# Second layer's recurrence: the inverse kept together with its transpose, levels masked by a predicated copy

**Profile.** One profiled execution on the slowest core, in us unless ns is written; L12 is line 12 of the kernel. 1 busy time (PEld: TensorE's weight loads), 2 busy tenths in 40 slices (PEclk: granted clock), 3 DMA queues, 4 the chain that ended last, 5 costly groups with the idle time before them and its releaser, 6 DMA issues.

```text
span 1921.7 us, 42969 instructions
## 1 busy us (share of the span) xinstructions
PE 1759.2 (92%) x18617; PEld 1664.2 (87%) x18617; DVE 1017.3 (53%) x1463; ACT 766.2 (40%) x1025; POOL 175.8 (9%) x197
## 2 busy tenths in 40 slices
PE   7999878899999999998999877778799999999997
PEld 6999875899999999996988766765599999999997
DVE  4487775544433444456887646633744442444444
ACT  4353354354412222333465245532445531222243
POOL 1042550000000000110060000012010000000000
PEclk9999989899999999998999768877899999999998
DMA  4322241333332323321222200010144332233221
GB/s 129 89 67 56 56 111 32 99 111 87 96 91 66 87 87 104 109 68 34 67 66 79 56 3 4 4 36 14 28 99 122 87 98 79 76 87 100 87 67 58
DMA packets 234685, 139.03 MB, mean 72 GB/s; under 512 B 4720, under 2 KB 229360, under 8 KB 234544
## 3 DMA queue, kind: packets, MB, share of 16 engines
q1 hardware_dynamic: 226784, 116.73, 21.0%
q0 software_dynamic: 4880, 15.99, 3.3%
q10 hardware_dynamic: 2880, 4.21, 0.7%
HBM read 128.74 MB, written 8.16 MB: 71 GB/s over the span
## 4 chain that ended last, share of the span: by engine, by line
PE 79%; DVE 10%; ACT 5%; issue 3%; POOL 2%; DMA 1%; ACTq 0%; DVEq 0%; SPq 0%; POOLq 0%
PE ps L340 62%; PE ps L1870 2%; PE ps L2426 2%; PE ps L2420 1%; PE ps L1617 1%; ACT w_head L304 1%; DVE w_rest L309 1%; PE ps L1851 1%; POOL mix L973 1%; PE ps L1082 1%; PE ps L1158 1%; PE ps L2435 1%; PE ps L1889 1%; PE ps L2702 0%; POOL mix L974 0%
## 5 line engine op out<-in xcount | busy, mean ns | idle before, releaser
L340 PE MATMUL ps<-x_split,w_head 128*128 128x272 f32 (+1 forms) x5312 | 899.3, 292 | 24.7 <-DVE x_split L1407 8.6
L340 PEld LDWEIGHTS ps<-x_split,w_head 128*128 128x128 f32 x5312 | 763.3, 191 | 38.1 <-issue 27.6
L340 PE MATMUL ps<-x_split,w_rest 128*128 128x272 f32 (+1 forms) x2656 | 555.1, 291 | 0.0
L304 ACT ACTIVATE w_head<-w_raw 128x1024 fp32r<-128x1024 f32 (+1 forms) x205 | 227.1, 1108 | 583.3 <-PE ps L340 566.0
L340 PEld LDWEIGHTS ps<-x_split,w_rest 128*128 128x128 f32 x2656 | 420.7, 191 | 0.0
L309 DVE TENSOR_TENSOR w_rest<-w_raw,w_head 128x1024 fp32r<-128x1024 f32 (+1 forms) x205 | 268.0, 1307 | 173.5 <-ACT w_head L304 173.5
L340 PE MATMUL ps<-hidden_split,w_head 128*128 128x272 f32 x1408 | 233.2, 287 | 0.0
L340 PEld LDWEIGHTS ps<-hidden_split,w_head 128*128 128x128 f32 x1408 | 198.0, 188 | 0.0
L340 PE MATMUL ps<-hidden_split,w_rest 128*128 128x272 f32 x704 | 145.3, 287 | 0.0
L1448 DVE TENSOR_TENSOR hT<-hT,ps 128x544 f32<-128x544 f32 (+1 forms) x40 | 28.8, 721 | 161.2 <-PE ps L340 161.2
L340 PEld LDWEIGHTS ps<-hidden_split,w_rest 128*128 128x128 f32 x704 | 110.1, 188 | 0.0
(11 more groups left out here) (456 smaller groups left out, 2176.3 us busy)
## 6 DMA issues: line engine op xcount, KB each, us to landing
w_raw<-in_w_ffn_gate SPq DMA_DIRECT2D x44, 512.0 KB, 3.8
w_raw<-in_w_ffn_up SPq DMA_DIRECT2D x44, 512.0 KB, 3.8
w_raw<-in_w_ffn_down SPq DMA_DIRECT2D x32, 704.0 KB, 4.6
w_raw<-in_w_in_even SPq DMA_DIRECT2D x29, 512.0 KB, 3.9
w_raw<-in_w_ple_gate SPq DMA_DIRECT2D x16, 512.0 KB, 4.1
w_raw<-in_w_out_even SPq DMA_DIRECT2D x8, 512.0 KB, 4.1
w_raw<-in_rw_wr SPq DMA_DIRECT2D x8, 512.0 KB, 4.0
w_raw<-in_rw_wk SPq DMA_DIRECT2D x8, 512.0 KB, 3.9
```

The source lines that it names most:

```text
L304: act.activation(wh[:, s, 0:kt * P], raw[:, s, 0:kt * P], ACT.Copy).then_inc(head_ok[s], 1)
L340: mm = pe.matmul(ps[:, 2 * s + h, 0:half.stop - half.start], w[:, s, k * P:(k + 1) * P], x[:, k, half], start=first and k == 0, stop=k == ...
```

**Starting point.**

| What | Value |
|---|---|
| Median of 3 runs | 1924.35 us |
| Profiled execution, its own time | 1924.2 us |
| Its span in the profile | 1921.7 us |
| PE, DVE, ACT, POOL busy over the span | 1759.2, 1017.3, 766.2, 175.8 us |
| Recurrence with the samples | about 1085 to 1310 us of the span |
| 1085 to 1120 us: PE, DVE, ACT busy | 21.82, 19.99, 13.71 us, PE clock 0.50 |
| 1160 to 1200 us: PE, DVE, ACT busy | 29.63, 26.50, 21.55 us, PE clock 0.93 |
| 1200 to 1240 us: PE, DVE, ACT busy | 32.08, 26.51, 21.69 us, PE clock 0.85 |

**Computes.**

```python
def rwkv7_recurrence(r, log_w, k, v, kk, a, s0):
    # S_t = S_{t-1}(diag(w_t) - kk_t^T (kk_t*a_t)) + v_t^T k_t ;  o_t = S_t r_t
    def step(s, inp):
        r_t, lw_t, k_t, v_t, kk_t, a_t = inp
        s_kk = jnp.einsum('bhik,bhk->bhi', s, kk_t)
        s = (s * jnp.exp(lw_t)[:, :, None, :]
             - s_kk[..., :, None] * (kk_t * a_t)[..., None, :]
             + v_t[..., :, None] * k_t[..., None, :])
        return s, jnp.einsum('bhij,bhj->bhi', s, r_t)
    s_fin, o = lax.scan(step, s0, (r, log_w, k, v, kk, a))   # time leads
    return o, s_fin
```

**Modification.** The matrix now comes with its sign turned (the key factor is multiplied by -1), so that products are added or copied where they were subtracted. Five identity-filled tiles, `factors`, one for each level from 2 to 6, and a sixth, `first`, are filled once by GpSimd during the value projection and shared by all chunks. Part P multiplies the unmasked matrix with the even columns of the transposed inverse (32 columns of 64), and VectorE copies the masked elements of the product from PSUM into the level's identity tile (`level_factor`). Part X has two sets of 16 products: one gives the new rows of the inverse's transpose (left out at level 6), one the new columns of the inverse. ScalarE copies both out of PSUM, each 128 partitions by 256 columns. The subtraction, the transposes after the first, the masks of A and the row copies at each level are gone; the inverse stands on the partitions where it is used.

```diff
@@ pool_spread (GpSimd, value projection)
+            pool.wait_ge(*O2.dve.at("ones"))
+            pool.wait_ge(*O1.pe.at(f"nn{KT - 1}"))
+            for ap in (first, *factors):
+                mm = pool.tensor_copy(ap.rearrange("p (n t) -> p n t", t=CP), id64.unsqueeze(1).to_broadcast([P, 8, CP]))
+            mm.then_inc(*O2.pool.done("eye"))
@@ pe_stream
                 elif kind == "P":
-                    pe.wait_ge(*O2.dve.at(f"t{m}_{x}"))
+                    if x == 2:
+                        pe.wait_ge(*O2.act.at(f"aT{m}_0"))
+                        pe.wait_ge(*O2.dve.at(f"t{m}_2"))
+                    else:
+                        pe.wait_ge(*O2.act.at(f"X{m}_{x - 1}"))
                     for i, p, c in tile_heads:
-                        mm = pe.matmul(bank(c)[half(1 - p ^ c), i * CP:(i + 1) * CP], bTs[par][x % 2][half(1 - p), head_cols(c, i)],
-                                       xxs[par][half(1 - p), head_cols(c, i)], start=True, stop=True)
+                        r = half(1 - p)
+                        mm = pe.matmul(bank(c)[half(1 - p ^ c), i * CO:(i + 1) * CO], aTs[par][r, head_cols(c, i)],
+                                       even_columns(xxs[par][r, head_cols(c, i)], x), start=True, stop=True)
                 elif kind == "X":
-                    pe.wait_ge(*O2.act.at(f"P{m}_{x}"))
-                    for i, p, c in tile_heads:
-                        moving = xT2s[par][half(p), i * CP:(i + 1) * CP] if c else xTs[par][half(1 - p), head_cols(c, i)]
-                        mm = pe.matmul(bank(c)[half(1 - p), i * CO:(i + 1) * CO], pps[par][half(1 - p ^ c), head_cols(c, i)],
-                                       odd_columns(moving, x), start=True, stop=True)
+                    mm = pe_inverse(pe, m, x, bank)
...
+        def pe_inverse(pe, m, x, bank):
+            xT, w = xTs[m % 2], factor_of(x)
+            pe.wait_ge(*O2.dve.at(f"P{m}_{x}"))
+            if x == 2:
+                pe.wait_ge(*O2.act.at(f"y{m}"))
+            if x < LEVELSP:
+                for i, p, c in tile_heads:
+                    r = half(1 - p ^ c)
+                    pe.matmul(bank(c)[half(1 - p), 3 * P + i * CO:3 * P + (i + 1) * CO], xT[r, head_cols(c, i)],
+                              even_columns(w[r, head_cols(c, i)], x), start=True, stop=True)
+            for i in range(4):
+                for p, c in ((0, 0), (0, 1), (1, 1), (1, 0)):
+                    r = half(1 - p ^ c)
+                    at = P + P * c + i * CO
+                    mm = pe.matmul(bank(0)[r, at:at + CO], w[r, head_cols(c, i)],
+                                   odd_columns(xT[r, head_cols(c, i)], x), start=True, stop=True)
+            return mm
@@ act_stream and its helpers
-                elif m < SAMPLE and (kind == "P" or kind == "A"):
-                    other_rows(act, m, x - 1 if kind == "P" else LEVELSP)
+                if m < SAMPLE and kind == "X":
+                    act_inverse(act, m, x)
+                    if m < SAMPLE and kind == "aT":
+                        act.wait_ge(*O2.dve.at(f"Y{m}"))
...
+        def first_rows(act, m):
+            act.activation(xTs[m % 2][:, 0:256], first[:, 0:256], ACT.Copy)
             for p in range(2):
-                mm = act.activation(xT2s[m % 2][half(p), :], xTs[m % 2][half(1 - p), 256:512], ACT.Copy)
+                mm = act.activation(xTs[m % 2][half(p), 256:512], first[half(1 - p), 256:512], ACT.Copy)
+            mm.then_inc(*O2.act.done(f"y{m}"))
+
+        def act_inverse(act, m, x):
+            n = 1 << (x - 1)
+            act.wait_ge(*O2.pe.at(f"X{m}_{x}"))
+            parts = lambda ap: ap.rearrange("p (c x two s) -> p c x two s", c=2, two=2, s=n)
+            if x < LEVELSP:
+                rows = ps[:, bank_of(m, 0):bank_of(m, 0) + 2, 3 * P:4 * P].rearrange("p c (x s) -> p c x s", s=n)
+                act.activation(parts(xxs[m % 2])[:, :, :, 0, :], rows, ACT.Copy)
+            columns = ps[:, bank_of(m, 0), P:3 * P].rearrange("p (c x s) -> p c x s", c=2, s=n)
+            act.activation(parts(xTs[m % 2])[:, :, :, 1, :], columns, ACT.Copy).then_inc(*O2.act.done(f"X{m}_{x}"))
@@ first_inverse and the levels on VectorE
         def first_inverse(dve, m):
-            dve.tensor_tensor(view(bTs[par][1]), view(aTs[par]), lv[:, 0, :]..., ALU.mult)
-            dve.tensor_tensor(view(xTs[par]), one..., view(bTs[par][1]), ALU.subtract)
-            level_mask(dve, m, 2)
-            turned(dve, m, 2)
+            dve.wait_ge(*O2.pe.at(f"aT{m}_0"))
+            if m == 0:
+                dve.wait_ge(*O2.pool.at("eye"))
+            else:
+                dve.wait_ge(*O2.act.at(f"y{m - 1}"))
+                dve.wait_ge(*O2.dve.at(f"t{m - 1}_2"))
+            dve.copy_predicated(first.rearrange("p (c i t) -> p c i t", c=2, i=4),
+                                level_bits[:, 0:CP].unsqueeze(1).unsqueeze(1).to_broadcast([P, 2, 4, CP]),
+                                both(m, 256).rearrange("p c (i t) -> p c i t", i=4)).then_inc(*O2.dve.done(f"Y{m}"))
+            dve.wait_ge(*O2.dve.at(f"Y{m}"))
+            dve.transpose(xxs[m % 2], first).then_inc(*O2.dve.done(f"t{m}_2"))
+
+        def level_factor(dve, m, level):
+            n, at = 1 << (level - 1), CP + (level - 2) * CO
+            dve.wait_ge(*O2.pe.at(f"P{m}_{level}"))
+            if m:
+                dve.wait_ge(*O2.pe.at(f"X{m - 1}_{level}"))
+            out = even_columns(factor_of(level), level).rearrange("p (c i x) s -> p c i x s", c=2, i=4)
+            mask = level_bits[:, at:at + CO].rearrange("p (x s) -> p x s", s=n).unsqueeze(1).unsqueeze(1).to_broadcast(
+                [P, 2, 4, CO // n, n])
+            dve.copy_predicated(out, mask, both(m, P).rearrange("p c (i x s) -> p c i x s", i=4, s=n)).then_inc(
+                *O2.dve.done(f"P{m}_{level}"))
```

More of the change, by code:

```diff
@@ L129, in level_masks, with inverse_masks @@
     return masks
+def inverse_masks():
+    p, s = np.arange(P)[:, None] % CP, np.arange(CP)[None, :]
+    masks = level_masks(1, CP)
+    for level in range(2, LEVELSP + 1):
+        m = 1 << (level - 1)
+        even = s[:, s[0] % (2 * m) < m]
+        masks.append((p // (2 * m) == even // (2 * m)) & (p % (2 * m) >= m))
+    return np.concatenate(masks, 1).astype(np.float32)
 def head_spread():
@@ L1798, in trunk @@
         quad = nc.alloc_sbuf_tensor_at("odd_quad", [P, 8704], F32, offset=xs_byte)
-        odd_levels = nc.alloc_sbuf_tensor_at("odd_levels_on_chip", [P, LEVELSP * CP], F32, offset=wh_byte + 4 * D)
+        odd_levels = nc.alloc_sbuf_tensor_at("odd_levels_on_chip", [P, CP + (LEVELSP - 1) * CP // 2], F32, offset=wh_byte + 4 * D)
         resetO = tab[:, 0:T]
@@ L1807, in trunk @@
         batO = tab[:, 1056:1064]
-        lvP = odd_levels[:, :].rearrange("p (l t) -> p l t", l=LEVELSP)
+        level_bits = odd_levels[:, :].bitcast(mybir.dt.int32)
         def pool_low(pool):
@@ L2245, in key_tile @@
             dve.wait_ge(*O1.dve.at(f"k0{t}"))
-            dve.tensor_tensor(e2, a_of(t), e2, ALU.mult).then_inc(*O1.dve.done(f"be{t}"))
+            dve.scalar_tensor_tensor(out=e2, in0=a_of(t), scalar=-1.0, in1=e2, op0=ALU.mult, op1=ALU.mult).then_inc(
+                *O1.dve.done(f"be{t}"))
             dve.tensor_tensor(qrF[:, t, 0, :], raw_k, qrF[:, t, 0, :], ALU.mult)
@@ L2269, in norm_sums @@
         def norm_sums(dve):
+            dve.wait_ge(*O1.dve.at(f"end{KT - 1}"))
+            for k in range(4):
+                r = slice(32 * k, 32 * k + 32)
+                dve.tensor_copy(id32[r, :], ident[r, r])
+            for k in range(2):
+                mm = dve.tensor_copy(id64[half(k), :], ident[half(k), half(k)])
+            mm.then_inc(*O2.dve.done("ones"))
             dve.wait_ge(*O1.act.at("halves"))
@@ L2325, in trunk @@
         g2, spread = quad[:, 0:D], quad[0:HC, D:2 * D]
[L2327 to L2333, removed]
+        factors = [mix[:, 21760 + 512 * k:22272 + 512 * k] for k in range(LEVELSP - 1)]
+        first = mix[:, 24832:25344]
+        aTs = [quad[:, 2560:3072], quad[:, 0:512]]
+        inverse_at = 512, 1536
+        xxs, xTs = ([quad[:, at + k:at + k + 512] for at in inverse_at] for k in (0, 512))
+        aTS, bTS = low2[0][:, 0:P], [low2[0][:, P:2 * P], low2[0][:, 2 * P:3 * P]]
+        xTS, xxS, ppS = (low2[1][:, k * P:(k + 1) * P] for k in range(3))
         sAs = [quad[:, 3328:3840], quad[:, 4864:5376]]
@@ L2350, in odd_columns, with even_columns, factor_of @@
             return ap.rearrange("p (x two s) -> p x two s", two=2, s=1 << (level - 1))[:, :, 1, :]
+        def even_columns(ap, level):
+            return ap.rearrange("p (x two s) -> p x two s", two=2, s=1 << (level - 1))[:, :, 0, :]
+        def factor_of(level):
+            return factors[level - 2]
         def parts_of(m):
@@ L2371, in readers @@
                 return ("dve" if x % 2 else "act",)
+            if kind == "X":
+                return ("act",) if m < SAMPLE else ("dve",)
             return ("act",) if kind in ("aT", "P", "vt", "kt") else ("dve",)
```

(67 more changed lines are left out.)

**After the run.** Change in run time: +1.4%.

The changed kernel takes 1953.88 us (median of 4 runs, 1944.86 to 1957.42) against 1924.98 us before (4 runs): a ratio of 1.0142, 95% interval 1.0119 to 1.0166, 29 us slower. The forecast was 1906 us. The profiled execution spans 1955.6 us against 1921.7 us.

The account below looks back on a forecast made before the run. The prediction took round trips between engines, not one engine, to bound the recurrence. Its terms, 18 + 15 + 9 - 26 = 16 us saved, plus a hoped-for few us from a higher clock, gave 1906 us, range 1893 to 1922.

Parts of the forecast that it names:

- The failed step: Part X, four levels of five: a second set of 16 products charged 26 us on TensorE; nothing charged for the other set.
- The set that was priced: Part X, second set at four levels of five: 32 sets at 0.82 us add 26 us, nearly all inside the round trip.
- The gain: Recurrence: 42 us saved by shorter level work (18), chunk starts (15) and shorter queues (9), before 26 us of added products.
- 18 for shorter work in each level: Between a level's products: about 1.73 us becomes 1.25, one handover less; up to 22 us over 40 levels, 18 counted.
- 15 at the starts of the eight chunks: Chunk start, ScalarE's copy to first level-two product: 3.42 us becomes about 1.5, about 15 us over eight chunks.
- 9 from shorter queues: ScalarE loses two row copies per level (0.83 us), VectorE a full-width mask; 9 us saved.
- The durations: Per level: predicated copy 0.42 us like the subtraction, two ScalarE copies 0.415 us each, 1.25 us together.
- The start of a chunk: ScalarE's copy to first level-two product: 3.42 us, cut to about 1.5 by a predicated copy and one transpose.
- no gain while the first two chunks run: First two chunks: the clock is low, so levels with the added set of products should not gain; no separate size.
- The bound: Recurrence: round trips, not one engine; TensorE waits for VectorE and ScalarE in each of 40 levels, two chunks partly hiding this.
- a denser stream of products: TensorE in the recurrence: denser work may hold the clock higher, worth a few more us beyond the summed terms.
- The rival: Levels: predicated copy 0.84 us and added products at low clock throughout, half a microsecond more each, near 1935 us; slower: 0.08.

**Why the prediction was wrong.**

**The main cause.** The changed kernel is 29 us slower because TensorE's products took 49 us more in the recurrence (busy for 214.6 us against 165.3, in part through a lower clock, see below), while its idle time there fell by only 15 us (from 57.8 to 43.0). Part X of a level, the step that updates the inverse, was one set of 16 products (35.9 us of busy time over the recurrence) and became two sets (89.8 us). In a timing experiment with the set for the new transposed rows left out and the set for the new columns spread over all four squares of the array (its output is another one), the kernel took 1906.85 us instead of 1953.88: these two costs are 47 us. What is left of the change, the relief of VectorE and ScalarE above all, is worth 19 us (1906.85 against 1925.9 us of the kernel before on the same chip). The difference of the two, 28 us, is the loss by construction and no check of its own.

**The failed step: a set that was not priced.** The prediction charged 26 us for one added set at four levels of five and nothing for the other, as if it cost what part X had cost. That step failed. A product of 64x64 reads one half of the partitions and writes one half; the four pairs of halves are called squares of the array here. The new set for the columns keeps each block on the partition half it comes from, so that its products use two of the four squares. At the high clock it held TensorE for 1.04 us where the rows' set just before it took 0.48, and 1.83 us where that took 0.87 at the low clock. Spreading it over four squares (and two PSUM banks) made it 0.47 us and the kernel 17.3 us faster by the medians, 20 us by the ratios. Putting the old kernel's part X on two squares, with nothing else changed, made that kernel about 15 us slower. Writing to two PSUM banks instead of one, still on two squares, changed the time by 2.9 us, within the spread. The squares could be read from the diff: the slices of rows read and rows written, for each of four products in a row.

The Trainium skill, on the page "TensorEngine Tiling (Array Packing)", section "Key Properties", says that different tiles can load weights and multiply in parallel. The trace agrees: four squares by turns take 0.47 us for 16 products, two squares 1.04. The page "TensorE: Matmul & The Clock Gate" of the Trainium skill, section "The mechanism", says that a weight load overlaps running products only where its row group differs. That alone would not tell the changed kernel from the one with four squares: the row halves alternate in the same order in both, and only the halves written (and the banks) differ, at 0.47 against 1.04 us.

**The set that was priced.** 26 us for the added rows was about right. Leaving that set out saved 24.4 us by the medians (21 us by the ratios) with the other set on two squares, and 29.8 us (27) with it on four (1936.6 to 1906.85). It was also right that it does not hide.

**The gain.** The prediction counted 42 us: 18 for shorter work in each level, 15 at the starts of the eight chunks, 9 from shorter queues. It measured 19 us in all. The error lies in taking work that was made shorter for time that TensorE waits. The prediction says that TensorE waits in each of the 40 levels, for the transpose before part P and for ScalarE's copy before part X. The trace of the kernel before shows such waits 20 and 19 times, 31.4 us in all, starts of chunks included. Two of the four groups of these waits are in the rows that the prediction cites; these are the other two (L2426 is part X and L2420 part P, L2525 ScalarE's copy and L2573 the transpose; line, releaser, total us, times, longest):

```profile
PE ps L2426 <- ACT odd_quad L2525: 7.5, 9, 1.9
PE ps L2420 <- DVE odd_quad L2573: 6.5, 9, 1.4
```

The 33 us of the levels and the starts could not come out of these waits. With both costs out, the waits for the levels' work were 16.9 us, 14.5 less. No run separates the three terms.

The durations were not at fault: the predicated copy took 0.48 us in the mean (0.42 estimated) and ScalarE's copies 0.38 and 0.39 (0.415 estimated), 1.25 us together as estimated.

The start of a chunk shows how a shorter path came to nothing. The prediction took it from 3.42 us to about 1.5. Before, 3.4 to 3.6 us lay between the start of ScalarE's copy of the new matrix, which comes first there, and the chunk's first product of level 2 (5.2 us for the second chunk). In the changed kernel VectorE's predicated copy comes first, straight from PSUM. From its start to that product it is 1.6 us in the first two chunks, as predicted, but 2.7 to 3.4 us in the other six. The timeline of the changed kernel at such a start (L2457 is part P, L2626 and L2630 are the new chunk's predicated copy and transpose, L2579 is ScalarE's copy of the matrix, L2641 the other chunk's predicated copy for its level 6, L2502 that chunk's products for the new columns, L2447 the products that give the new matrix):

```profile
1182.17 0.63 PE L2457 MATMUL ps<-odd_quad 64*64 64x32 f32 x28
1182.39 0.73 DVE L2626 COPY_PREDICATED mix<-odd_levels_on_chip,ps 128x512 f32<-128x512 int32 x1 [2.65 <-PE ps L2447]
1183.15 0.60 ACT L2579 ACTIVATE odd_quad<-ps 128x512 f32<-128x512 f32 x1 [1.85 <-DVE mix L2626]
1183.16 0.71 DVE L2630 STREAM_TRANSPOSE odd_quad<-mix 128x512 f32<-128x512 f32 x1
...
1183.79 0.40 DVE L2641 COPY_PREDICATED mix<-odd_levels_on_chip,ps 128x256 f32<-128x256 int32 x1
...
1184.25 1.51 PE L2502 MATMUL ps<-odd_quad,mix 64*64 64x32 f32 x29 [1.45 <-DVE mix L2641]
1185.47 0.31 PE L2457 MATMUL ps<-odd_quad 64*64 64x32 f32 x1
```

The new chunk's matrix is copied and transposed at 1183.87, 1.48 us after its predicated copy began, but its first product starts at 1185.47, 3.08 us after. The other chunk's level 6 comes first in TensorE's program, and its predicated copy stands behind the new chunk's copy and transpose on VectorE. TensorE had issued the product for it by about 1182.8 and then idled for 1.45 us. In this chunk the saving of 1.9 us at the start shrank to 0.3. Over the last six chunks it is 2.0 us in all, and with both costs out 4.5 us (2.4 to 3.5 us a start). Of the 8.6 us that the second set waits for VectorE in the changed kernel, 6.2 stand at these six starts.

The prediction also expected no gain while the first two chunks run. With both costs out, the stretch from the start to the state products of chunk 1 took 47.6 us against 54.8, which is 7 of the 17 us by which the recurrence became shorter; the mean granted clock there was 0.60 against 0.53.

Two things can have taken gain away, and no run tests either. One is the lower clock over the six chunk periods, below. The other is that both chunks in flight share one tile for each level, so that one chunk's predicated copy has to wait until the other's products have read it. While the first two chunks ran, VectorE waited three times for that in the changed kernel, 9.6 us, and 4.7 us with both costs out.

**The bound.** The prediction named round trips as the bound, and that held in the changed kernel as well. Doing each level's predicated copy twice (0.48 us, 40 times, 19 us) made it 18 us slower, with TensorE busy in 86% of the stretch. TensorE's added products lie in the same round trips, and most of their time came through too. The 9 us counted for shorter queues are shown by no run by themselves.

**The clock.** The prediction hoped that a denser stream of products would hold TensorE's clock higher. The granted clock over six chunk periods was 0.85 before and 0.74 after. Within the changed kernel the chunk at 0.86 took 24.4 us and those at 0.67 and 0.68 took 28.2 to 29.3 us, so that the clock makes part of the loss larger. How much can be estimated from whole executions: the changed kernel's fastest, 1944.86 us, had a granted clock of 0.938 over its span, where the kernel before took 1922.6 to 1927.5 us at 0.938; those at 0.928 and 0.929 took 1955.05 and 1957.42. By that, about 20 of the 29 us stay at an equal clock and some 9 go with the lower one; it rests on one execution. The clock is not the cause of the order of the runs: with both costs out it was 0.76 over the six periods, and the kernel was 19 us faster than before. It may have kept that gain smaller: two executions with the same products, those with one bank and with two, took 144.1 us for six periods at 0.74 and 133.8 us at 0.82.

**The rival.** The strongest way to the other side, as the prediction put it, was a predicated copy twice as long together with added products at the low clock throughout (1935 us). Neither happened in full: the copy took 0.69 to 0.73 us in 8 of its 40 runs, and the clock was low for a part of the time. The measured 1953.88 us lies beyond it, and it too had no price for the second set, worth 17 to 20 us.

**What to carry to other kernels.**

Where small products share the array, price a set by the squares that its consecutive products use, read from the partition halves they read and write, and not by their number: the two diagonal squares instead of four doubled a set here (other pairs were not run). In a round trip through several in-order engines, products added on the busiest engine and copies added on a mostly idle one both came through for most of their length (21 to 30 us for 28 us of products, 18 for 19 us of copies); busy shares of 86% and 30% did not tell which of them would be free. Count as gain only what the waits in the trace allow: work that is shortened where nobody waits for it gives nothing. A shorter start for one chunk is worth little when the other chunk's step is queued behind it on the same engine.

**What was not expected of the hardware.**

A predicated copy from PSUM, with an int32 mask that is broadcast over the heads, costs little more than plain work of its size: 0.73 us for 128x512, and 0.40 to 0.44 us for 128x256 in 32 of 40, where the subtraction of the same size took 0.42. The other eight, those of level 2, which write two columns and skip two, took 0.69 to 0.73 us. That subtraction took no longer at level 2; whether the short runs of columns are the reason was not tested.

The granted clock did not follow TensorE's busy share. Each figure is of one profiled execution. Over the six chunk periods the kernel before had 0.85 with 77% busy; with part X on two squares it had 0.90 with 79% busy. The changed kernel had 0.74 with 86%, and with both costs out 0.76 with 85% (109.08 of 129.00 us). With the rows' set out and two squares it was 0.74 with one bank and 0.82 with two, at 88% busy in both. What in the new stream of products lowers it stays open; no run was made for it.
